# Last down projection by token ranges, its weights kept, result rows turned and stored between products

## The chip, the cores and the metric

The kernel runs on one core of a Trainium2 chip. The metric is the device time of one execution in microseconds; of three executions of the kernel before the median is 2154.48 us (2143.73 to 2165.66). Engine names are those of the profile: PE (matmuls), PEld (its weight loads), DVE, ACT, POOL, and SP, which issues most DMAs.

## The reference

One step of a one-layer decoder for a prompt of 1024 tokens and eight single-token samples, 1032 token columns in all. After the two mixers (attention and a gated recurrence) comes a gated feed-forward layer with a causal convolution of width 3 over tokens:

```python
xn2 = rms_norm(x, norm2_g)
ext = jnp.concatenate([conv_state.astype(xn2.dtype), xn2 @ w_gate], axis=1)
c = conv_b + sum(conv_w[j] * ext[:, j:j + L] for j in range(CONV_W))
x = x + (jax.nn.silu(c) * (xn2 @ w_up)) @ w_down      # w_down: 2816 x 1024
return x, ..., ext[:, -(CONV_W - 1):]                 # y, and the last gate rows
```

The change touches the last quarter of `@ w_down`, the writing of `x` as `y_prompt` (1024 x 1024) and `y_sample` (8 x 1024), and the writing of the last gate rows (`conv_prompt`, `conv_sample`).

## The kernel before

Activations lie with channels on the partitions: `x2` is 128 x 8 blocks x 1032 tokens. Every float32 product is made of three passes in fp32r (`three_pass`, L242): high weight by high activation, high by low, low by high. So each weight block of 128 channels goes through a chain of four: SP loads it into one of two buffers `raw`; ACT copies it to `wh` (high part, L436); DVE subtracts to get `wl` (low part, L488), which counts up `raw_free`; PE may then use it, and SP may load over `raw`. The blocks are numbered (units), and waits are on these counts.

`finish` (L261) does the feed-forward layer in four groups of 6, 6, 6 and 4 blocks of hidden channels. In each group, for each hidden block, PE makes a gate and an up product (L675), DVE and ACT make the convolution, the activation and the hidden block's two parts `hh` and `hl` (L540 to L583; `hid` at L578 reads the up product's banks). Then comes the group's part of the down projection (`down`, L683): for each of the eight output channel blocks all 1032 tokens as three pieces of 344 columns, in three PSUM banks; the second channel block uses three others. DVE adds the result to `x2` (L600). Each engine has its own list of instructions in order, and an instruction that waits holds back all behind it on that engine. Before, the down part is a loop over pairs of channel blocks on all engines (`down_turn`, L464 and L594).

`store_y` (L711) is a block of its own and starts when all engines have ended `finish`. PE turns `x2` back to token rows, nine tiles of 128 tokens (the last has 8) in two halves of four transposes (L729); ACT copies the first half to the store buffer `ys` (L744), DVE the second (L753), and SP stores the tile (L764). `ys` holds three tiles, so tile n waits for the store of tile n-3 to land. Behind the nine tiles PE turns the 22 blocks of the last gate rows (L734), DVE copies them in one instruction (L755), and SP stores them with two DMAs.

Of the kernel before, what the change touches and what calls it, by code (L numbers as in the profile page):

```python
# [10 lines left out]
F32 = mybir.dt.float32  # L11
FR = mybir.dt.float32r
I32 = mybir.dt.int32
ALU = mybir.AluOpType
# [22 lines left out]
def rows(tt):  # L37
    return P if tt < 8 else NS
# [222 lines left out]
def finish(c, io, x_at, o_at):  # L261
# [38 lines left out]
    act_c = at_("act_c", [P, NT], F32, m_at + 6 * row)  # L300
    hid = at_("hid", [P, NT], F32, m_at + 7 * row)
    state_rows = at_("state_rows", [2 * NS, FF], F32, m_at + (KD + 5) * row)

# [9 lines left out]
    bank_free = [c.sem(f"f_bank_free{i}") for i in range(2)]  # L313
    prod = [c.sem(f"f_prod{i}") for i in range(2)]
    win, st_in, st_t, st_s = c.sem("win_out"), c.sem("st_in"), c.sem("st_t"), c.sem("st_s")
    w_v = io["w_in"][0].rearrange("(k p) n -> p k n", p=P)
# [10 lines left out]
    GEND = len(FF_GROUPS) - 1  # L327
    BASE = NM // 2
    cols = lambda t: slice(t * TC, (t + 1) * TC)
    three = lambda x: x.rearrange("p (u t) -> p u t", u=3)  # L330

    with nc.Block() as block:

        @block.sync
        def _(sp):
# [44 lines left out]
            for g, n in enumerate(FF_GROUPS):  # L380
                with sp.Fori(0, n) as i:
                    load(i * 2 + units[g], 0, g_v, i * P + starts[g] * P, KD)
                    load(i * 2 + (units[g] + 1), 1, u_v, i * P + starts[g] * P, KD)
                with sp.Fori(0, KD // 2) as i:
                    for b in range(2):
                        load(i * 2 + (units[g] + 2 * n + b), b, d_v[:, starts[g]:starts[g] + n, :],
                             i * (2 * P) + b * P, n)
            sp.wait_ge(win, 16 * 9)

        @block.scalar  # L390
        def _(act):
# [40 lines left out]

            def high_in_loop(u, b, half):
                act.wait_ge(w_in[b], half * 16 + 16)
                act.wait_ge(prod[b], half + (1 - BASE))
                act.activation(wh[:, b, :, :], raw[:, b, :, :], ACT.Copy).then_inc(hi, 1)  # L436

            def tile(g, i, first):
                h0 = units[g] // 2
                t0 = starts[g]  # L440
                high_in_loop(i * 2 + (units[g] + 1), 1, i + h0)
                if first:
                    high_in_loop(units[g] + 2, 0, h0 + 1)
                    act.wait_ge(inv, 1)
                    act.activation(rs[:, :], acc[:, :], ACT.Sqrt).then_inc(root, 1)
                    act.preload_act_table(ACT.Silu)
                act.wait_ge(bank_free[0], i + (h0 + (2 - BASE)))
                act.activation(tail[:, bass.ds(i + t0, 1), :].rearrange("p a t -> p (a t)"), gate[:, SEQ:2 + NT],
                               ACT.Copy).then_inc(tail_d, 1)
                if not first:  # L450
                    high_in_loop(i * 2 + (units[g] + 2), 0, i + (h0 + 1))
                act.wait_ge(cv, i * 6 + (6 * t0 + 12))
                act.activation(act_c[:, :], act_c[:, :], ACT.Silu).then_inc(act_done, 1)
                act.wait_ge(hid_done, i + (t0 + 1))
                act.activation(hh[:, bass.ds(i, 1), :].rearrange("p a t -> p (a t)"), hid[:, :], ACT.Copy).then_inc(hh_done, 1)

            for g, n in enumerate(FF_GROUPS):
                if g == 0:
                    tile(0, 0, True)
                with act.Fori(1 if g == 0 else 0, n) as i:  # L460
                    tile(g, i, False)
                h1 = units[g] // 2 + n

# [5 lines left out]
                if g < GEND:  # L469
                    with act.Fori(0, KD // 2) as i:  # L470
                        down_turn(i, False)
                else:
                    with act.Fori(0, KD // 2 - 1) as i:
                        down_turn(i, False)
                    down_turn(KD // 2 - 1, True)

        @block.vector
        def _(dve):
# [6 lines left out]

            def low(u, b):
                dve.wait_ge(hi, u + 1)
                dve.tensor_tensor(wl[:, b, :, :], raw[:, b, :, :], wh[:, b, :, :].bitcast(F32), ALU.subtract).then_inc(raw_free, 1)  # L488

# [49 lines left out]

            def tile(g, i, first):  # L540
                h0 = units[g] // 2
# [12 lines left out]
                if not first:  # L554
                    low(i * 2 + (units[g] + 2), 0)
                dve.wait_ge(bank_free[0], i + (h0 + (2 - BASE)))
# [28 lines left out]
            for g, n in enumerate(FF_GROUPS):  # L585
                if g:
                    dve.wait_ge(h_free, g)
                if g == 0:
                    tile(0, 0, True)
                with dve.Fori(1 if g == 0 else 0, n) as i:  # L590
                    tile(g, i, False)
                h1 = units[g] // 2 + n

# [8 lines left out]
                if g < GEND:  # L602
                    with dve.Fori(0, KD // 2) as i:
                        down_turn(i, False)
                else:
                    with dve.Fori(0, KD // 2 - 1) as i:
                        down_turn(i, False)
                    down_turn(KD // 2 - 1, True)

        @block.tensor  # L610
        def _(pe):
# [81 lines left out]
            for g, n in enumerate(FF_GROUPS):  # L693
# [4 lines left out]
                with pe.Fori(1 if g == 0 else 0, n) as i:  # L698
                    for b in range(2):
                        product(i * 2 + (units[g] + b), b, i + h0)  # L700
                with pe.Fori(0, KD // 2) as i:
                    for b in range(2):
                        down(i * 2 + (units[g] + 2 * n + b), b, i + (h0 + n), g, n)
                pe.sem_inc(h_free, 1)

    c.base = t_at
    store_y(c, io, tail, m_at)
    c.base = low0


def store_y(c, io, tail, r_at):  # L711

    nc = c.nc
    ys = c.low("ys", [P, 3, D])
    rows_out = nc.alloc_sbuf_tensor_at("rows_out", [2 + NS, FF], F32, offset=r_at)
    yt, ev_a, ev_v, tail_t, tail_s, tail_out = (c.sem(x) for x in ("yt", "yev_a", "yev_v", "tail_t", "tail_s", "tail_out"))
    out = [c.sem(f"y_out{i}") for i in range(3)]
    with nc.Block() as block:

        @block.tensor  # L720
        def _(pe):
            for tt in range(NTT):
                n = rows(tt)
                for half in range(2):
                    u = 2 * tt + half
                    if u >= 8:
                        pe.wait_ge(ev_v if half else ev_a, (u - 8) // 2 + 1)
                    for j in range(4):
                        mm = pe.transpose(c.psum[0:n, u % 8, j * P:(j + 1) * P], c.x2[:, 4 * half + j, tt * P:tt * P + n], c.ident[:, :])  # L729
                    mm.then_inc(yt, 1)  # L730
            pe.wait_ge(ev_a, 8)
            pe.wait_ge(ev_v, 8)
            for k in range(KF):
                mm = pe.transpose(c.psum[0:10, 2 + k // 4, (k % 4) * P:(k % 4 + 1) * P], tail[:, k, :], c.ident[:, :])  # L734
            mm.then_inc(tail_t, 1)

        @block.scalar
        def _(act):
            for tt in range(NTT):
                n = rows(tt)  # L740
                if tt >= 3:
                    act.wait_ge(out[tt % 3], 16 * (tt // 3))
                act.wait_ge(yt, 2 * tt + 1)
                act.activation(ys[0:n, tt % 3, 0:512], c.psum[0:n, (2 * tt) % 8, :], ACT.Copy).then_inc(ev_a, 1)  # L744

        @block.vector
        def _(dve):
            for tt in range(NTT):
                n = rows(tt)
                if tt >= 3:  # L750
                    dve.wait_ge(out[tt % 3], 16 * (tt // 3))
                dve.wait_ge(yt, 2 * tt + 2)
                dve.tensor_copy(ys[0:n, tt % 3, 512:1024], c.psum[0:n, (2 * tt + 1) % 8, :]).then_inc(ev_v, 1)  # L753
            dve.wait_ge(tail_t, 1)
            dve.tensor_copy(rows_out[:, 0:FF], c.psum[0:10, 2:8, :].rearrange("p b n -> p (b n)")[:, 0:FF]).then_inc(tail_s, 1)  # L755

        @block.sync
        def _(sp):
            for tt in range(NTT):
                n = rows(tt)  # L760
                sp.wait_ge(ev_a, tt + 1)
                sp.wait_ge(ev_v, tt + 1)  # L762
                dst = io["y_prompt"][0, tt * P:tt * P + n, :] if tt < 8 else io["y_sample"][:, 0, :]
                sp.dma_start(dst, ys[0:n, tt % 3, :]).then_inc(out[tt % 3], 16)  # L764
            sp.wait_ge(tail_s, 1)
            sp.dma_start(io["conv_prompt"][0, 0], rows_out[0:2, 0:FF]).then_inc(tail_out, 16)
            sp.dma_start(io["conv_sample"][0, :, 1, :], rows_out[2:10, 0:FF]).then_inc(tail_out, 16)
            for i in range(3):
                sp.wait_ge(out[i], 48)
            sp.wait_ge(tail_out, 32)  # L770

# [1836 lines left out]
```

## Time and profile before

| | |
|---|---|
| three executions | 2143.73, 2154.48, 2165.66 us |
| profiled execution | 2153.18 us, its span 2151.5 us, mean granted TensorE clock 0.955 |
| PE busy | 2005.3 us, 93% of the span |
| DVE, ACT, POOL busy | 860.3 (40%), 573.1 (27%), 155.2 us (7%) |
| last down group, first to last product | 2084.68 to 2130.04 us |
| from there to the end of the span | 21.5 us |

How to read it: times on the axis are microseconds from the start of the span. A matmul is pipelined, so its own duration (0.32 us for 344 columns) overlaps the next one's, and the pace is the distance between starts. "Busy" of PE therefore does not say how fast it goes. The granted clock is given as a share of 2.4 GHz: 1.00, or 0.50 for 1.2 GHz. "A <- B" in the waits says that A waited and B ended the wait. Of the profiled execution's 2153.18 us, 1.7 lie outside its span.

### The profile page before, as it was taken

To read this page: it belongs to the slowest core of one execution; us is meant where nothing else is said; L and a number is where in the kernel's file an instruction comes from. 1 tells how busy PE (TensorE), PEld (TensorE's weight loads), DVE (VectorE), ACT (ScalarE), POOL (GpSimd) and SP (SyncE) were. 2 spreads that over 40 slices of the span, in tenths; PEclk is the share of its full clock that TensorE was granted. 3 is DMA by queue.
4 is the path that set the end of the run, shared out by engine and by line. 5 is a ranking of instruction groups with operands and counts; after the bars stand their busy time and mean duration, and the time that the engine had idled before them with its cause. 6 is when DMAs were issued, how large, how long until landed. Compare 5 with 4: busy or idle time off the path is not lost. (4 is left out here: it accounts for less than half of the span.)

```text
span 2151.5 us, 39896 instructions
## 1 busy us (share of the span) xinstructions
PE 2005.3 (93%) x16434; PEld 1754.7 (82%) x16434; DVE 860.3 (40%) x1666; ACT 573.1 (27%) x1168; POOL 155.2 (7%) x214
## 2 busy tenths in 40 slices
PE   5899899999959699897999999999999999999997
PEld 4767666655645598886888889999999999999997
DVE  6224035555502257731222224454334533542444
ACT  5134146555502123421111112221111211121111
POOL 4000101000030023320000000000000000000000
PEclk8899959999979699977999999999999999999999
DMA  8422443000072611212122114211111111111112
GB/s 237 63 67 95 178 127 91 1 2 2 2 208 101 218 33 33 52 41 58 57 69 67 51 40 117 60 50 44 44 49 49 41 47 49 49 39 51 48 34 96
DMA packets 164656, 148.26 MB, mean 69 GB/s; under 512 B 7681, under 2 KB 152018, under 8 KB 163586
## 3 DMA queue, kind: packets, MB, share of 16 engines
q1 hardware_dynamic: 153444, 123.77, 19.0%
q0 software_dynamic: 6208, 17.67, 3.2%
q10 hardware_dynamic: 4864, 4.84, 0.9%
q8 instruction: 102, 1.67, 0.3%
q14 instruction: 38, 0.31, 0.0%
HBM read 120.54 MB, written 29.99 MB: 70 GB/s over the span
## 5 line engine op out<-in xcount | busy, mean ns | idle before, releaser
L246 PE MATMUL psum<-xgh,t_wh 128*128 128x344 f32 x1056 | 338.0, 320 | 0.0
L247 PE MATMUL psum<-xgl,t_wh 128*128 128x344 f32 x1056 | 337.3, 319 | 0.0
L248 PE MATMUL psum<-xgh,t_wl 128*128 128x344 f32 x1056 | 337.2, 319 | 0.0
L248 PEld LDWEIGHTS psum<-xgh,t_wl 128*128 128x128 f32 x1056 | 198.5, 188 | 0.0
L247 PEld LDWEIGHTS psum<-xgl,t_wh 128*128 128x128 f32 x1056 | 198.3, 188 | 0.1
L246 PEld LDWEIGHTS psum<-xgh,t_wh 128*128 128x128 f32 x1056 | 198.3, 188 | 0.1
L246 PE MATMUL psum<-hh,t_wh 128*128 128x344 f32 x528 | 168.7, 319 | 0.0
L247 PE MATMUL psum<-hl,t_wh 128*128 128x344 f32 x528 | 168.3, 319 | 0.0
L248 PE MATMUL psum<-hh,t_wl 128*128 128x344 f32 x528 | 168.0, 318 | 0.0
L246 PE MATMUL psum<-xh,t_wh 128*128 128x344 f32 x384 | 136.3, 355 | 1.7 <-DVE t_wl L488 1.7
L488 DVE TENSOR_TENSOR t_wl<-t_raw,t_wh 128x1024 fp32r<-128x1024 f32 x100 | 121.9, 1219 | 34.3 <-ACT t_wh L436 29.2
L436 ACT ACTIVATE t_wh<-t_raw 128x1024 fp32r<-128x1024 f32 x75 | 79.2, 1056 | 204.7 <-PE psum L248 204.7
L246 PE MATMUL psum<-wh_n,xh 128*128 128x512 f32 (+3 forms) x288 | 113.0, 392 | 19.5 <-DVE wl_n L850 19.4
L247 PE MATMUL psum<-xl,t_wh 128*128 128x344 f32 x384 | 123.3, 321 | 0.0
L248 PE MATMUL psum<-xh,t_wl 128*128 128x344 f32 x384 | 123.2, 321 | 0.0
L246 PE MATMUL psum<-xh,r_wh 128*128 128x344 f32 x288 | 103.3, 359 | 7.9 <-DVE r_wl L1515 7.9
L247 PE MATMUL psum<-wl_n,xh 128*128 128x512 f32 (+3 forms) x288 | 108.6, 377 | 0.0
L248 PE MATMUL psum<-wh_n,xl 128*128 128x512 f32 (+3 forms) x288 | 108.5, 377 | 0.0
L600 DVE TENSOR_TENSOR x2b<-x2b,psum 128x1032 f32 (+1 forms) x32 | 39.3, 1229 | 163.4 <-PE psum L248 163.4
L248 PEld LDWEIGHTS psum<-hh,t_wl 128*128 128x128 f32 x528 | 99.2, 188 | 0.0
L247 PEld LDWEIGHTS psum<-hl,t_wh 128*128 128x128 f32 x528 | 99.1, 188 | 0.0
L246 PEld LDWEIGHTS psum<-hh,t_wh 128*128 128x128 f32 x528 | 99.1, 188 | 0.0
(420 smaller groups left out, 3664.9 us busy)
## 6 DMA issues: line engine op xcount, KB each, us to landing
t_raw<-in_w_gate SPq DMA_DIRECT2D x22, 512.0 KB, 3.8
t_raw<-in_w_up SPq DMA_DIRECT2D x22, 512.0 KB, 3.8
t_raw<-in_w_down SPq DMA_DIRECT2D x24, 384.0 KB, 3.4
cmp_pages<-in_cache_kv SPq DMA_DIRECT2D x64, 128.0 KB, 2.1
t_raw<-in_w_in SPq DMA_DIRECT2D x16, 512.0 KB, 5.2
raw_n<-in_w_in SPq DMA_DIRECT2D x24, 256.0 KB, 3.5
r_raw<-in_w_in SPq DMA_DIRECT2D x12, 512.0 KB, 3.9
xh_copy<-xh SPq DMA_DIRECT2D x1, 4128.0 KB, 12.6
```

Of the source, the lines that this page charges most:

```text
L246: pe.matmul(out, wh, xh, start=(first and k == 0), stop=False)
L247: pe.matmul(out, wh, xl, start=False, stop=False)
L248: mm = pe.matmul(out, wl, xh, start=False, stop=(last and k == n - 1))
L436: act.activation(wh[:, b, :, :], raw[:, b, :, :], ACT.Copy).then_inc(hi, 1)
L488: dve.tensor_tensor(wl[:, b, :, :], raw[:, b, :, :], wh[:, b, :, :].bitcast(F32), ALU.subtract).then_inc(raw_free, 1)
L600: dve.tensor_tensor(y, y, c.psum[:, 3 * b:3 * b + 3, 0:TC], ALU.add).then_inc(bank_free[b], 1)
```

## The change

- In the last group the eight down products are cut by tokens: range 0 is tokens 0 to 383, range 1 is 384 to 767, range 2 is 768 to 1031. Each range goes over all eight channel blocks, with one PSUM bank a product, four banks in turn. The other four banks are for turning.
- The weights of this group (4 x 128 x 128 a channel block) are loaded and split once, in range 0, and kept: blocks 0 and 1 in `wh` and `wl`, blocks 2 to 7 in `dh` and `dl`, which lie where `xgh` lay. `raw` is used in halves, so that four loads fit.
- In range 0 PE turns the 22 blocks of gate rows between products, four at a time, and ACT copies them. In ranges 1 and 2 PE turns the three token tiles of the range before; ACT and DVE copy them, and SP stores them. Tiles 6, 7 and 8 come after the last product. The block `store_y` is gone; its work stands in `finish`.
- Products 0 to 3 of the group wait for both bank semaphores, the gate's and the up product's.

The diff, cut to its core (`last(...)` picks the kept weights of a block; `NL` is 4; `UL` is the unit number of the first down block):

```diff
+    RANGES = ((0, 384), (384, 768), (768, NT))
+    turns = [[0, 1, 2], [3, 4, 5], [6, 7, 8]]
...
 # SP
+            for d in range(KD):
+                upper = (d // 2) % 2
+                sp.wait_ge(raw_free, UL + d + 1 if d < 2 else UL + d - 1)
+                sp.dma_start(raw[:, d % 2, 4 * upper:4 * upper + NL, :], d_v[:, KF - NL:KF, d * P:(d + 1) * P])...
+            for tt in range(NTT):
+                sp.wait_ge(ev_a, tt + 1)
+                sp.wait_ge(ev_v, tt + 1)
+                sp.dma_start(dst, ys[0:n, tt % 3, :]).then_inc(out[tt % 3], 16)
+                if tt == 2:
+                    sp.wait_ge(tail_s, 6)
+                    sp.dma_start(io["conv_prompt"][0, 0], ...)
+                    sp.dma_start(io["conv_sample"][0, :, 1, :], ...)
...
 # ACT
+            def last_high(d):
+                act.wait_ge((w_up if upper else w_in)[d % 2], ...)
+                act.wait_ge(prod[1 if d >= 2 else d], UL // 2 - BASE + 1)
+                act.activation(last(wh, dh, d), raw[...], ACT.Copy).then_inc(hi, 1)
+            def tail_rows(j):
+                act.wait_ge(tail_t, j + 1)
+                act.activation(rows_out[...], c.psum[0:10, 4 + j % 4, 0:w], ACT.Copy).then_inc(tail_s, 1)
+            def store(tt):
+                if tt >= 3:
+                    act.wait_ge(out[tt % 3], 16 * (tt // 3))
+                act.wait_ge(yt, 2 * tt + 1)
+                act.activation(ys[0:n, tt % 3, 0:512], ...).then_inc(ev_a, 1)
+            for d in range(1, KD):
+                last_high(d)
+                if d >= 2:
+                    tail_rows(d - 2)
+            for tt in range(NTT):
+                store(tt)
...
 # DVE
+            for r, (a, b) in enumerate(RANGES):
+                for ch in range(KD):
+                    n = KD * r + ch
+                    if r == 0 and ch + 1 < KD:
+                        last_low(ch + 1)          # waits for hi, counts up raw_free
+                    dve.wait_ge(dn, n + 1)
+                    dve.tensor_tensor(x2[:, ch, a:b], x2[:, ch, a:b], c.psum[:, n % 4, 0:b - a], ALU.add).then_inc(dn_free, 1)
+                    if r and ch in (3, 5, 7):
+                        store(turns[r - 1][(ch - 3) // 2])
+            for tt in turns[2]:
+                store(tt)
...
 # PE
+            for r, (a, b) in enumerate(RANGES):
+                for ch in range(KD):
+                    n = KD * r + ch
+                    if r == 0:
+                        pe.wait_ge(raw_free, UL + ch + 3)     # low part of block ch
+                    if n >= 4:
+                        pe.wait_ge(dn_free, n - 3)
+                    else:
+                        pe.wait_ge(bank_free[0], UL // 2 - BASE + 1)
+                        pe.wait_ge(bank_free[1], UL // 2 - BASE + 1)
+                    for k in range(NL):
+                        if n == 0:
+                            pe.wait_ge(h_ready, KF - NL + k + 1)
+                        mm = three_pass(pe, c.psum[:, n % 4, 0:b - a], [... hh[:, k, a:b], hl[:, k, a:b]], ...)
+                    mm.then_inc(dn, 1)
+                    if r == 0 and ch >= 2:
+                        turn_tail(ch - 2)         # four transposes (the last time two), then tail_t
+                    if r and ch >= 2:
+                        if ch == 2:
+                            pe.wait_ge(dn_free, KD * r)
+                        turn_y(turns[r - 1][(ch - 2) // 2], ch % 2)
+            pe.wait_ge(dn_free, 3 * KD)
+            for tt in turns[2]:
+                turn_y(tt, 0)
+                turn_y(tt, 1)
```

## Rows read from the trace of the kernel before

**Rows 1.** The windows of the end: us; busy of PE, PEld, DVE, ACT, POOL; clock; DMA.

```profile
2084.68:2130.04 45.36, 45.32 (x290) 45.00 (x288) 19.02 (x17) 8.38 (x8) 0.00 (x0) 1.00 0.10 29
2130.04:2131.59 1.55, 0.00 (x0) 0.03 (x1) 1.23 (x1) 0.00 (x0) 0.00 (x0) 1.00 0.00 0
2131.59:2144.80 13.21, 10.62 (x94) 9.48 (x94) 6.21 (x9) 5.37 (x9) 0.00 (x0) 1.00 0.82 321
2144.80:2151.50 6.70, 0.00 (x0) 0.00 (x0) 3.08 (x1) 0.00 (x0) 0.00 (x0) 0.71 0.11 17
```

**Rows 2.** The chain of waits in order of time, its end: start, us, what.

```profile
2138.29 3.06 DMA out_y_prompt<-ys
2142.21 2.58 PE psum L734 x22
2144.78 0.02 issue
2144.81 3.08 DVE rows_out L755
```

**Rows 3.** PE in order of time, 344 wide and 280 wide: start, us, instruction.

```profile
2126.08 0.32 PE L246 MATMUL psum<-hh,t_wh 128*128 128x344 f32 x1
2129.68 0.32 PE L248 MATMUL psum<-hh,t_wl 128*128 128x344 f32 x1
195.03 0.29 PE L246 MATMUL psum<-wh_n,xh 128*128 128x280 f32 x1
196.84 0.29 PE L248 MATMUL psum<-wh_n,xl 128*128 128x280 f32 x1
```

**Rows 4.** The timeline between the last tile and the down group, PE, DVE, ACT, DVE.

```profile
2084.68 0.32 PE L246 MATMUL psum<-hh,t_wh 128*128 128x344 f32 x1
2084.95 1.23 DVE L578 TENSOR_TENSOR hid<-act_c,psum 128x1032 f32<-128x1032 f32 x1 [1.27 <-PE psum L248]
2086.31 1.07 ACT L455 ACTIVATE hh<-hid 128x1032 f32 x1 [3.89 <-DVE hid L578]
2087.53 1.23 DVE L582 TENSOR_TENSOR hl<-hid,hh 128x1032 f32 x1 [1.35 <-ACT hh L455]
```

**Rows 5.** Groups of instructions: count, busy us, mean ns, idle before and its releaser.

```profile
L2101 DVE TENSOR_TENSOR o_tmp<-rsb,psum 128x384 f32<-128x384 f32 x32 | 17.6, 550 | 1.3 <-ACT rsb L2140 1.1
L850 DVE TENSOR_TENSOR wl_n<-raw_n,wh_n 128x512 fp32r<-128x512 f32 x24 | 16.0, 691 | 29.8 <-ACT wh_n L833 29.6
L833 ACT ACTIVATE wh_n<-raw_n 128x512 fp32r<-128x512 f32 x24 | 14.4, 627 | 31.1 <-DMA raw_n<-in_w_in 29.7 <-PEq L107 1.4
```

**Rows 6.** The timeline of the turning of result tiles.

```profile
2131.59 8.05 PE L729 MATMUL psum<-ident,x2b 128*128 128x128 f32 x72 [1.59 <-PEq L332]
2132.26 0.60 ACT L744 ACTIVATE ys<-psum 128x512 f32<-128x512 f32 x1 [12.38 <-PE psum L729]
2132.70 0.69 DVE L753 COPY ys<-psum 128x512 f32<-128x512 f32 x1 [1.43 <-PE psum L729]
2133.13 0.60 ACT L744 ACTIVATE ys<-psum 128x512 f32<-128x512 f32 x1 [0.28 <-PE psum L729]
```

**Rows 7.** DMA issues (KB, us to landing), SP's timeline, and SP's own waits.

```profile
out_y_prompt<-ys SPq DMA_DIRECT2D x8, 512.0 KB, 3.1
t_raw<-in_w_down SPq DMA_DIRECT2D x8, 256.0 KB, 2.7
2148.20 0.28 SPq L767 DMA_DIRECT2D out_conv_sample<-rows_out  x1
SPq L770 <- DMA out_conv_sample<-rows_out: 2.5, 1, 2.5
```

**Rows 8.** Windows with the granted clock (PEclk): early in the run, and the end.

```profile
118.00:126.00 8.00, 4.54 (x15) 2.48 (x15) 4.76 (x10) 3.74 (x8) 0.00 (x0) 1.00 0.45 125
126.00:130.00 4.00, 3.61 (x12) 2.92 (x13) 1.45 (x6) 1.21 (x6) 1.08 (x2) 0.61 0.16 59
2131.60:2144.80 13.20, 10.61 (x94) 9.47 (x94) 6.21 (x9) 5.37 (x9) 0.00 (x0) 1.00 0.82 321
```

More of the change, by code:

```diff
@@ L301, in finish @@
     hid = at_("hid", [P, NT], F32, m_at + 7 * row)
+    dh = at_("down_high", [P, KD - 2, 4, P], FR, x_at + KD * row)
+    dl = at_("down_low", [P, KD - 2, 4, P], FR, x_at + KD * row + (KD - 2) * 4 * P * 4)
+    ys = at_("ys", [P, 3, D], F32, o_at + 4 * row)
+    rows_out = at_("rows_out", [2 + NS, FF], F32, o_at)
     state_rows = at_("state_rows", [2 * NS, FF], F32, m_at + (KD + 5) * row)
@@ L314, in finish @@
     prod = [c.sem(f"f_prod{i}") for i in range(2)]
+    w_up = [c.sem(f"tw_up{i}") for i in range(2)]
+    dn, dn_free, yt, ev_a, ev_v, tail_t, tail_s, tail_out = (
+        c.sem(x) for x in ("dn", "dn_free", "yt", "yev_a", "yev_v", "tail_t", "tail_s", "tail_out"))
+    out = [c.sem(f"y_out{i}") for i in range(3)]
     win, st_in, st_t, st_s = c.sem("win_out"), c.sem("st_in"), c.sem("st_t"), c.sem("st_s")
@@ L328, in finish @@
     BASE = NM // 2
+    NL = FF_GROUPS[GEND]
+    UL = units[GEND] + 2 * NL
+    RANGES = ((0, 384), (384, 768), (768, NT))
+    turns = [[0, 1, 2], [3, 4, 5], [6, 7, 8]]
     cols = lambda t: slice(t * TC, (t + 1) * TC)
     three = lambda x: x.rearrange("p (u t) -> p u t", u=3)
+    last = lambda ring, kept, d: ring[:, d, 0:NL, :] if d < 2 else kept[:, d - 2, :, :]
     with nc.Block() as block:
@@ L383, in _ @@
                     load(i * 2 + (units[g] + 1), 1, u_v, i * P + starts[g] * P, KD)
[L384 to L387, printed above, removed]
+                if g < GEND:
+                    with sp.Fori(0, KD // 2) as i:
+                        for b in range(2):
+                            load(i * 2 + (units[g] + 2 * n + b), b, d_v[:, starts[g]:starts[g] + n, :],
+                                 i * (2 * P) + b * P, n)
+            for d in range(KD):
+                upper = (d // 2) % 2
+                sp.wait_ge(raw_free, UL + d + 1 if d < 2 else UL + d - 1)
+                sp.dma_start(raw[:, d % 2, 4 * upper:4 * upper + NL, :], d_v[:, KF - NL:KF, d * P:(d + 1) * P])\
+                  .then_inc((w_up if upper else w_in)[d % 2], 16)
+            for tt in range(NTT):
+                n = rows(tt)
+                sp.wait_ge(ev_a, tt + 1)
+                sp.wait_ge(ev_v, tt + 1)
+                dst = io["y_prompt"][0, tt * P:tt * P + n, :] if tt < 8 else io["y_sample"][:, 0, :]
+                sp.dma_start(dst, ys[0:n, tt % 3, :]).then_inc(out[tt % 3], 16)
+                if tt == 2:
+                    sp.wait_ge(tail_s, 6)
+                    sp.dma_start(io["conv_prompt"][0, 0], rows_out[0:2, 0:FF]).then_inc(tail_out, 16)
+                    sp.dma_start(io["conv_sample"][0, :, 1, :], rows_out[2:10, 0:FF]).then_inc(tail_out, 16)
+            for i in range(3):
+                sp.wait_ge(out[i], 48)
+            sp.wait_ge(tail_out, 32)
             sp.wait_ge(win, 16 * 9)
@@ L431, in _, with high_in_loop, tile @@
                 act.activation(gh[:, w, :], x2[:, w, :], ACT.Copy, scale=c.ct[:, 8 + w:9 + w]).then_inc(g_hi, 1)
-            def high_in_loop(u, b, half):
+            def high_in_loop(u, b, half, nk=KD):
                 act.wait_ge(w_in[b], half * 16 + 16)
                 act.wait_ge(prod[b], half + (1 - BASE))
-                act.activation(wh[:, b, :, :], raw[:, b, :, :], ACT.Copy).then_inc(hi, 1)
-            def tile(g, i, first):
+                act.activation(wh[:, b, 0:nk, :], raw[:, b, 0:nk, :], ACT.Copy).then_inc(hi, 1)
+            def tile(g, i, first, nk=KD):
                 h0 = units[g] // 2
@@ L450, in tile @@
                 if not first:
-                    high_in_loop(i * 2 + (units[g] + 2), 0, i + (h0 + 1))
+                    high_in_loop(i * 2 + (units[g] + 2), 0, i + (h0 + 1), nk)
                 act.wait_ge(cv, i * 6 + (6 * t0 + 12))
@@ L459, in _ @@
                     tile(0, 0, True)
-                with act.Fori(1 if g == 0 else 0, n) as i:
+                with act.Fori(1 if g == 0 else 0, n if g < GEND else n - 1) as i:
                     tile(g, i, False)
+                if g == GEND:
+                    tile(g, n - 1, False, NL)
                 h1 = units[g] // 2 + n
@@ L471, in _ @@
                         down_turn(i, False)
-                else:
-                    with act.Fori(0, KD // 2 - 1) as i:
-                        down_turn(i, False)
-                    down_turn(KD // 2 - 1, True)
+            def last_high(d):
+                u = UL + d
+                upper = (d // 2) % 2
+                if upper:
+                    act.wait_ge(w_up[d % 2], 16 * (d // 4 + 1))
+                else:
+                    act.wait_ge(w_in[d % 2], 16 * (UL // 2 + 1 + d // 4))
+                act.wait_ge(prod[1 if d >= 2 else d], UL // 2 - BASE + 1)
+                act.activation(last(wh, dh, d), raw[:, d % 2, 4 * upper:4 * upper + NL, :], ACT.Copy).then_inc(hi, 1)
+            def tail_rows(j):
+                act.wait_ge(tail_t, j + 1)
+                w = min(4, KF - 4 * j) * P
+                act.activation(rows_out[:, 4 * j * P:4 * j * P + w], c.psum[0:10, 4 + j % 4, 0:w], ACT.Copy).then_inc(tail_s, 1)
+            def store(tt):
+                n = rows(tt)
+                if tt >= 3:
+                    act.wait_ge(out[tt % 3], 16 * (tt // 3))
+                act.wait_ge(yt, 2 * tt + 1)
+                act.activation(ys[0:n, tt % 3, 0:512], c.psum[0:n, 4 + 2 * (tt % 2), :], ACT.Copy).then_inc(ev_a, 1)
+            for d in range(1, KD):
[4 more added lines that the diff above has]
+                store(tt)
         @block.vector
@@ L484, in _, with low @@
             dve.tensor_copy(st[:, :, :].rearrange("p k r -> p (k r)"), c.psum[:, 7, 0:KF * 16]).then_inc(st_s, 1)
-            def low(u, b):
+            def low(u, b, nk=KD):
                 dve.wait_ge(hi, u + 1)
-                dve.tensor_tensor(wl[:, b, :, :], raw[:, b, :, :], wh[:, b, :, :].bitcast(F32), ALU.subtract).then_inc(raw_free, 1)
+                dve.tensor_tensor(wl[:, b, 0:nk, :], raw[:, b, 0:nk, :], wh[:, b, 0:nk, :].bitcast(F32), ALU.subtract).then_inc(raw_free, 1)
             def merged_low(ch):
@@ L538, in scale, with tile @@
                 dve.reciprocal(acc[:, :], rs[:, :]).then_inc(inv, 1)
-            def tile(g, i, first):
+            def tile(g, i, first, nk=KD):
                 h0 = units[g] // 2
@@ L554, in tile @@
                 if not first:
-                    low(i * 2 + (units[g] + 2), 0)
+                    low(i * 2 + (units[g] + 2), 0, nk)
                 dve.wait_ge(bank_free[0], i + (h0 + (2 - BASE)))
@@ L589, in _ @@
                     tile(0, 0, True)
-                with dve.Fori(1 if g == 0 else 0, n) as i:
+                with dve.Fori(1 if g == 0 else 0, n if g < GEND else n - 1) as i:
                     tile(g, i, False)
+                if g == GEND:
+                    tile(g, n - 1, False, NL)
                 h1 = units[g] // 2 + n
@@ L604, in _, with last_low, store @@
                         down_turn(i, False)
[L605 to L608, printed above, removed]
+            def last_low(d):
+                upper = (d // 2) % 2
+                dve.wait_ge(hi, UL + d + 1)
+                dve.tensor_tensor(last(wl, dl, d), raw[:, d % 2, 4 * upper:4 * upper + NL, :], last(wh, dh, d).bitcast(F32),
+                                  ALU.subtract).then_inc(raw_free, 1)
+            def store(tt):
+                n = rows(tt)
+                if tt >= 3:
+                    dve.wait_ge(out[tt % 3], 16 * (tt // 3))
+                dve.wait_ge(yt, 2 * tt + 2)
+                dve.tensor_copy(ys[0:n, tt % 3, 512:1024], c.psum[0:n, 5 + 2 * (tt % 2), :]).then_inc(ev_v, 1)
+            for r, (a, b) in enumerate(RANGES):
[9 more added lines that the diff above has]
+                store(tt)
         @block.tensor
@@ L700, in _ @@
                         product(i * 2 + (units[g] + b), b, i + h0)
[L701 to L707, printed above, removed]
-    c.base = low0
[L711 to L770, printed above, removed]
@@ new lines, in _, with turn_tail @@
+                if g < GEND:
+                    with pe.Fori(0, KD // 2) as i:
+                        for b in range(2):
+                            down(i * 2 + (units[g] + 2 * n + b), b, i + (h0 + n), g, n)
+                    pe.sem_inc(h_free, 1)
+            def turn_tail(j):
+                if j >= 4:
+                    pe.wait_ge(tail_s, j - 3)
+                else:
+                    pe.wait_ge(tail_d, KF)
+                for k in range(4 * j, min(4 * j + 4, KF)):
+                    mm = pe.transpose(c.psum[0:10, 4 + j % 4, (k % 4) * P:(k % 4 + 1) * P], tail[:, k, :], c.ident[:, :])
+                mm.then_inc(tail_t, 1)
@@ new lines, in turn_y @@
+            def turn_y(tt, half):
+                n = rows(tt)
+                if tt < 2:
+                    pe.wait_ge(tail_s, 6)
+                else:
+                    pe.wait_ge(ev_v if half else ev_a, tt - 1)
+                for j in range(4):
+                    mm = pe.transpose(c.psum[0:n, 4 + 2 * (tt % 2) + half, j * P:(j + 1) * P],
+                                      x2[:, 4 * half + j, tt * P:tt * P + n], c.ident[:, :])
+                mm.then_inc(yt, 1)
+            for r, (a, b) in enumerate(RANGES):
[5 more added lines that the diff above has]
+                        pe.wait_ge(dn_free, n - 3)
+                    else:
+                        pe.wait_ge(bank_free[0], UL // 2 - BASE + 1)
[3 more added lines that the diff above has]
+                            pe.wait_ge(h_ready, KF - NL + k + 1)
+                        mm = three_pass(pe, c.psum[:, n % 4, 0:b - a],
+                                        [(last(wh, dh, ch)[:, k, :], last(wl, dl, ch)[:, k, :], hh[:, k, a:b], hl[:, k, a:b])],
+                                        first=(k == 0), last=(k == NL - 1))
+                    mm.then_inc(dn, 1)
[5 more added lines that the diff above has]
+                        turn_y(turns[r - 1][(ch - 2) // 2], ch % 2)
```

## The prediction

> **What bounds the kernel now.** I read the windows over the end first [rows 1]. From 2084.68 to 2130.04 us, the last down group, PE is busy 45.32 of 45.36 us, DVE 19.02 and ACT 8.38: the products set the pace and the work on their weights lies beside them. From 2130.04 to 2151.50 us no product runs: 21.5 us, 1.0% of the span. The chain of waits [rows 2] gives what fills it: turning of result tiles, a store that must land (3.06 us) before its buffer is used again, the turning of 22 conv blocks (2.58), one copy of them (3.08), the last DMA. So the change can take no more than part of 21.5 us, and it pays for that with whatever it puts into a stretch that PE bounds.
>
> **Length of a product.** The 288 matmuls stay and so does their total of columns, but they are cut 384, 384 and 264 wide. Pitches in the trace [rows 3]: 344 wide, 23 steps in 3.60 us, 0.1565 each; 280 wide, 14 steps in 1.81 us, 0.1293. A line through both puts 384 at 0.1735 and 264 at 0.1225. A product of one channel (12 matmuls) is then 2.08 us in ranges 0 and 1, 1.47 in range 2, all of them 45.1 us: the widths change nothing.
>
> **Start of the group.** Before, the first down product waits for the gate banks alone and starts at 2084.68 [rows 4]. After, it waits also for the second bank semaphore, which follows the hidden product on DVE (2084.95 + 1.23 = 2086.18): start about 2086.23. Its first three blocks take 9 x 0.1735 = 1.56 us, to 2087.79, since a channel has a third of the columns. The fourth needs DVE's `hl`, done at 2087.53 + 1.23 = 2088.76; before, three times the columns covered that wait. The product ends at 2088.81 + 0.52 = 2089.33. The next low part stands behind `hl` on DVE, 0.69 us for 128x512 [rows 5], so product 1 starts at 2089.50. Waits of 1.55 + 1.02 + 0.17: 2.7 us.
>
> **The order on ACT in range 0.** This step decides. ACT's list is: high part of channel d, `tail_rows(d-2)`, high part of d+1. `tail_rows(0)` waits for the first conv turning, which PE issues behind product 2. High part 3 stands behind that wait on ACT, low part 3 on DVE waits for high part 3, and product 3 on PE for low part 3. From channel 3 on all is in series: product 2.08; from the start of four transposes to the start of the copy 0.67 (2131.59 to 2132.26), copy of 512 columns 0.60 [rows 6]; high part 0.63, low part 0.69 [rows 5]; two handovers of some 0.04 (the trace has 0.02 at the end of the chain [rows 2], 0.13 and 0.15 between DVE and ACT [rows 4]; I take the lower, as these waits too are on constants outside a loop). Period 4.75 us. PE's own work in it is 2.08 and four transposes at 0.117 (22 took 2.58 [rows 2]), 2.55. Stall 2.20 us, for channels 3 to 7: 11.0 us. Bounds: nothing, if the list ran ahead; 12 with handovers of 0.15. I take 11.0, as each term has its row. The loads are not late: four halves of the weight buffer are filled ahead, and each of the other four has more than a period against 2.7 us to landing for 256 KB [rows 7].
>
> **Work put between products.** 22 conv transposes, 2.58 us, and 11 half tiles of four transposes ahead of the last product's end: eight run in 0.87 us (2132.26 to 2133.13 [rows 6]), a half tile in 0.44, together 4.8. This is PE time in a stretch that PE bounds, paid in full: 7.4 us. ACT's copy (0.60), DVE's copy (0.69 [rows 6]) and DVE's addition of 384 columns (0.55 [rows 5]) lie beside some 2.5 us of PE a channel: nothing, and if that cover went, DVE would add 1.24 us a channel. SP issues six of the nine stores in ranges 1 and 2, some 5 us apart, against 3.1 us to landing for 512 KB [rows 7]: hidden. The two conv DMAs stand in SP's queue behind the third store and ahead of the fourth, long before the end; POOL has no part in this.
>
> **The new end.** Products end at 2129.84 + 2.7 + 11.0 + 7.4 = 2151.0 (before, the last one's pitch ended at 2129.68 + 0.16 [rows 3]). The last addition, 264 columns, 0.42 by the slope between the 384 and 512 rows [rows 5], lies beside the second half of tile 5; PE may turn tile 6 at 2151.7. DVE's copy of tile 5 stands behind that addition: done 2152.35, DMA at 2152.44. Tiles 6 and 7 follow by 0.87 us, their DMAs at 2153.6 and 2154.5. Tile 8 needs tile 5's buffer: landed 3.1 us after issue, 2155.5, copy 0.69, DMA at 2156.3. The landing of so small a store is bounded by the last DMA before (issued 2148.20, 0.28, then a wait of 2.5 [rows 7], 2.8 in all) and by 3.1 for 512 KB; I take 2.8, the nearer in size: 2159.1, and 0.5 to the end of the span as before (2151.5 less 2151.0). New span 2159.6; from the products' end 8.6 us, where it was 21.7: 13.1 us gained.
>
> **Sum.** -13.1 + 2.7 + 11.0 + 7.4 = +8.0 us. The profiled execution took 2153.18, 1.3 under the median of 2154.48. Forecast 2161, +0.3%.
>
> **The clock in the stalled stretch.** Each period has about 2.2 us without PE work. The trace has both outcomes [rows 8]: after 8 us with 15 matmuls, PE busy 4.54, the granted clock, 1.00 until then, averaged 0.61 over the next 4 us, so it had gone from 2.4 to 1.2 GHz in part of them; but at the end 94 transposes and no other PE work, busy 10.61 of 13.20 us, left it at 1.00. Here there would be 12 matmuls and four transposes in 4.75 us, denser than the stretch ahead of that fall, so I take the full clock.
>
> The Trainium skill, TensorE: Matmul & The Clock Gate, Part 4 (PE-mode transpose), says that transposes do not count as PE work for the clock. By it the stalled stretch is emptier than I count and rival 2 would be the likeliest, 2174; the row of 94 transposes at 1.00 does not agree with it, and the sum above stays by the row.
>
> **Rivals.**
> 1. *No series.* PE's own 2.55 us sets range 0: 11.0 us less, 2150. For it: ACT (0.63 + 0.60) and DVE (0.69 + 0.55) each fit well inside 2.55. Against: one list in order, with the wait ahead of the high part. Chance 0.13.
> 2. *Slower: the clock falls in range 0.* Place: channels 3 to 7. Price: at half the clock PE's 2.55 us of a period double at most, 5 x 2.55 = 12.8 us: 2174, +0.9%. It decides (over 1%, 2176 and more) if the low clock also takes one product of range 1, 2.1 us more. For it: the fall to 0.61; against: the fuller stretch here, and ranges 1 and 2 have no gaps. Chance 0.14.
> 3. *Faster by over 1%.* At best, with no stall and no start wait, it is 13.1 - 7.4 = 5.7 us less, 2147; over 1% would need 21.5, the whole end. Chance of 2147 or less 0.05.
>
> **How the numbers follow.** The forecast has 0.65, the rivals 0.13, 0.14 and 0.05, and 0.03 is for what no row shows. About 1% is what a measurement of this kernel can tell from no change: the three runs shown go from 2143.73 to 2165.66, -10.8 to +11.2 around their median. That spread around the forecast is 2150 to 2172; rival 1 less 4 us of it, and rival 2 with one more, give 2146 to 2175, which leaves some 0.15 out. Inside 1% (2133 to 2176) lie all cases but the upper edges of rival 2 and of the spread: slower 0.08, faster 0.02, same 0.90.
>
> **What would show it.** In the changed profile: PE stalls of about 2.2 us before products 3 to 7 of range 0, released by DVE's low part, which waited for ACT, which waited for PE; a period near 4.75 us there, then 2.1 us without gaps in range 1; the first product some 1.5 us later; the products' end 21 us later on the axis, and under 9 us from there to the end; the clock at 1.00 until then. I am wrong if range 0 runs at 2.6 us a channel (rival 1), if the clock there reads below 1.00 (rival 2), or if ranges 1 and 2 show waits for PSUM or for the stores' buffers.

## The result and the profile after

The changed kernel takes 2169.9 us (median of 20 runs, 2160.04 to 2177.44), the kernel before 2156.61 us (20 runs, 2143.73 to 2165.66): ratio 1.0061, 95% interval 1.0048 to 1.0075, about 13 us slower. The profiled span is 2164.4 us. The forecast was 2161 in a range of 2146 to 2175, no change at the 1% bound.

Executions also differ ahead of the change: on the axes of the profiled ones the last up product ends between 2084 and 2091 us. So the kernels are best compared from that point on. From the timelines, in us, one profiled execution of each kernel: A is the start of the last up matmul, B that of the last down matmul, C the end of the span. The rows below the second are the experiments of the next section.

| kernel | A | B | C | A to B | B to C | A to C |
|---|---|---|---|---|---|---|
| before | 2084.52 | 2129.68 | 2151.54 | 45.16 | 21.86 | 67.02 |
| changed | 2084.34 | 2156.65 | 2164.44 | 72.31 | 7.79 | 80.10 |
| high parts first | 2091.24 | 2146.07 | 2153.88 | 54.82 | 7.81 | 62.63 |
| idle matmuls | 2088.94 | 2154.73 | 2162.52 | 65.79 | 7.80 | 73.59 |
| idle transposes | 2084.83 | 2150.62 | 2158.43 | 65.78 | 7.81 | 73.60 |
| up banks later | 2087.79 | 2159.69 | 2167.49 | 71.90 | 7.80 | 79.70 |
| three pieces first | 2087.17 | 2139.47 | 2147.27 | 52.30 | 7.80 | 60.11 |
| stores last | 2084.29 | 2134.34 | 2151.93 | 50.04 | 17.59 | 67.63 |
| all of it | 2090.80 | 2143.10 | 2150.79 | 52.30 | 7.69 | 59.99 |

The end became 14.1 us shorter and the products 27.2 us longer: +13.1, close to the difference of the medians (13.3).

These are windows of the changed kernel in the form of [rows 1]: the start with products 0 and 1, products 2 to 7 of range 0, range 1, range 2, and the end.

```profile
2084.50:2091.22 6.72, 4.77 (x26) 4.20 (x25) 4.22 (x5) 2.11 (x3) 0.00 (x0) 1.00 0.13 39
2091.22:2123.54 32.32, 22.71 (x95) 19.18 (x95) 6.34 (x11) 5.53 (x10) 0.00 (x0) 0.74 0.06 17
2123.54:2142.90 19.36, 19.36 (x123) 19.15 (x121) 5.78 (x11) 2.17 (x4) 0.00 (x0) 1.00 0.14 55
2142.90:2156.80 13.90, 13.90 (x120) 13.90 (x119) 5.41 (x11) 1.80 (x3) 0.00 (x0) 1.00 0.34 122
2156.80:2164.40 7.60, 3.41 (x30) 2.72 (x28) 3.19 (x5) 1.78 (x3) 0.00 (x0) 1.00 0.56 211
```

Before, PE was busy all through the products. Now range 0 has PE busy 22.71 of 32.32 us, at a mean granted clock of 0.74. Ranges 1 and 2 are full, at 1.00. Behind the products 7.6 us are left. Of the chain there, [rows 2], the turning and the copy of the gate rows are gone, and one wait for a store remains, the last tile's.

Four of the waits in the end of the changed kernel, by engine, line and releaser (total us, times, longest):

```profile
ACT rows_out L521 <- PE psum L796: 30.2, 6, 5.9
DVE down_low L671 <- ACT down_high L516: 23.9, 5, 5.8
PE psum L246 <- DVE down_low L671: 9.6, 5, 1.9
PE psum L246 <- DVEq L640: 1.6, 1, 1.6
```

It is a circle: ACT's copy of gate rows waits for PE, DVE's low part for ACT's high part, PE for the low part, five times. The rows of the first period (from the start of one product to that of the next), PE first, then ACT, then DVE; "..." marks rows left out:

```profile
2086.30 0.41 PE L246 MATMUL psum<-hh,t_wh 128*128 128x384 f32 x1 [1.65 <-DVEq L640]
2088.42 0.44 PE L246 MATMUL psum<-hh,t_wh 128*128 128x384 f32 x1 [0.30 <-DVE hl L642]
...
2093.30 0.60 PE L796 MATMUL psum<-ident,gate_tail 128*10 128x128 f32 x4
2095.82 0.48 PE L246 MATMUL psum<-hh,down_high 128*128 128x384 f32 x1 [1.92 <-DVE down_low L671]
```

```profile
2093.94 0.59 ACT L521 ACTIVATE rows_out<-psum 10x512 f32<-10x512 f32 x1 [5.80 <-PE psum L796]
2094.43 0.61 ACT L516 ACTIVATE down_high<-t_raw 128x512 fp32r<-128x512 f32 x1
```

```profile
2095.08 0.69 DVE L671 TENSOR_TENSOR down_low<-t_raw,down_high 128x512 fp32r<-128x512 f32 x1 [3.11 <-ACT down_high L516]
```

Product 2 ends, four transposes start at 2093.30, the copy starts at 2093.94 (0.64 later, 0.67 forecast), high part 3 at 2094.43, low part 3 at 2095.08, product 3 at 2095.82. High part 3 starts 10.1 us after A and does not lack its data: in the first experiment high parts 2, 3 and 4 run in a row from 3.2 us after A. It stands in the list behind the copy. The first two PE rows answer to [rows 4]: product 0 starts at 2086.30 behind the up product's banks, and waits once more, until 2088.42, for DVE's `hl`.

The five periods as windows, each from the start of a product to the next (2 to 3, ..., 6 to 7):

```profile
2091.22:2095.82 4.60, 2.68 (x17) 2.26 (x16) 1.30 (x3) 1.11 (x2) 0.00 (x0) 1.00 0.19 57
2095.82:2102.09 6.27, 4.35 (x16) 3.88 (x16) 1.16 (x3) 1.11 (x2) 0.00 (x0) 0.73 0.14 42
2102.09:2108.39 6.30, 4.38 (x16) 3.54 (x16) 1.16 (x3) 1.11 (x2) 0.00 (x0) 0.73 0.00 0
2108.39:2114.25 5.86, 3.94 (x16) 3.10 (x16) 1.15 (x3) 1.11 (x2) 0.00 (x0) 0.62 0.01 3
2114.25:2121.23 6.98, 5.06 (x16) 4.20 (x16) 1.16 (x3) 1.11 (x2) 0.00 (x0) 0.59 0.00 0
```

The first period runs at 1.00 and takes 4.60 us. In the next four the granted clock averages 0.59 to 0.73, and they take 5.86 to 6.98 us. The pace of the matmuls in the timeline shows the two levels: starts 0.17 us apart in product 2, and 0.32 us apart in product 3:

```profile
2091.57 0.34 PE L248 MATMUL psum<-hh,down_low 128*128 128x384 f32 x1
2091.74 0.34 PE L246 MATMUL psum<-hh,down_high 128*128 128x384 f32 x1
...
2097.07 0.52 PE L247 MATMUL psum<-hl,down_high 128*128 128x384 f32 x1
2097.39 0.52 PE L248 MATMUL psum<-hh,down_low 128*128 128x384 f32 x1
```

So the clock falls to 1.2 GHz and comes back. What PE did before the first fall: 12 matmuls and four transposes, then nothing for 1.9 us.

### The profile page after: what moved, and what is told of

Its sections match the earlier page's. It is cut to its first block, busy times and chain, and to the rows that moved or that the text cites. A ratio compares the mean times of both kernels' runs of the same rounds, so it can differ in the third digit from the quotient of the medians.

```text
span 2164.4 us, 39784 instructions
## 1 busy us (share of the span) xinstructions
PE 2011.3 (93%) x16434; PEld 1759.5 (81%) x16434; DVE 855.5 (40%) x1681; ACT 572.5 (26%) x1174; POOL 155.4 (7%) x214
## 4 chain that ended last, share of the span: by engine, by line
PE 53%; DVE 0%; DMA 0%; ACT 0%; issue 0%; SPq 0%; DVEq 0%
PE psum L246 16%; PE psum L248 16%; PE psum L247 16%; PE psum L720 5%; DMA state_rows<-in_state_conv 0%; PE psum L806 0%; PE psum L796 0%; DVE down_low L671 0%; ACT down_high L516 0%; DMA out_y_prompt<-ys 0%; PE psum L699 0%; PE psum L756 0%; DVE ys L679 0%; DVE hl L642 0%; DVE hid L638 0%
## 5 line engine op out<-in xcount | busy, mean ns | idle before, releaser
L246 PE MATMUL psum<-hh,t_wh 128*128 128x344 f32 (+2 forms) x456 | 146.0, 320 | 2.0 <-DVEq L640 1.6
L247 PE MATMUL psum<-hl,t_wh 128*128 128x344 f32 (+2 forms) x456 | 145.4, 319 | 0.0
L248 PE MATMUL psum<-hh,t_wl 128*128 128x344 f32 (+2 forms) x456 | 145.1, 318 | 0.0
L548 DVE TENSOR_TENSOR t_wl<-t_raw,t_wh 128x1024 fp32r<-128x1024 f32 (+1 forms) x93 | 112.9, 1215 | 33.7 <-ACT t_wh L469 28.6
L469 ACT ACTIVATE t_wh<-t_raw 128x1024 fp32r<-128x1024 f32 x68 | 71.3, 1049 | 179.5 <-PE psum L248 179.5
L247 PE MATMUL psum<-xl,r_wh 128*128 128x344 f32 x288 | 95.8, 333 | 0.0
L248 PE MATMUL psum<-xh,r_wl 128*128 128x344 f32 x288 | 95.8, 333 | 0.0
L450 ACT ACTIVATE t_sg<-psum 128x344 f32<-128x344 f32 x48 | 22.0, 458 | 251.1 <-PE psum L720 251.1
L246 PEld LDWEIGHTS psum<-hh,t_wh 128*128 128x128 f32 x456 | 85.6, 188 | 2.7 <-issue 1.9
```

Source lines behind the costliest of these rows:

```text
L246: pe.matmul(out, wh, xh, start=(first and k == 0), stop=False)
L247: pe.matmul(out, wh, xl, start=False, stop=False)
L248: mm = pe.matmul(out, wl, xh, start=False, stop=(last and k == n - 1))
L450: act.activation(sg[:, n % 4, :], c.psum[:, 2 * (n % 4), 0:TC], ACT.Sigmoid).then_inc(sig, 1)
L469: act.activation(wh[:, b, 0:nk, :], raw[:, b, 0:nk, :], ACT.Copy).then_inc(hi, 1)
L548: dve.tensor_tensor(wl[:, b, 0:nk, :], raw[:, b, 0:nk, :], wh[:, b, 0:nk, :].bitcast(F32), ALU.subtract).then_inc(raw_free, 1)
```

## The experiments

Each ratio is to the kernel before, run again beside the experiment.

**High parts first.** One order on ACT is altered.

```diff
             for d in range(1, KD):
                 last_high(d)
-                if d >= 2:
-                    tail_rows(d - 2)
+            for j in range(KD - 2):
+                tail_rows(j)
```

> The changed kernel with one order altered: ACT makes all seven high parts of the last group before it copies the first turned gate rows. Theory A (the copy of gate rows stands ahead of the next high part, so product, turning, copy, high part and low part run in series, and the stalls lower the clock): no stall ahead of products 3 to 7 of range 0, a period of about 2.55 us there at a clock of 1.00, the five periods 12.8 us long where they were 30.0, and a time about 17 us below the changed kernel, 2153, ratio to before 0.998. Theory B (the high parts are late because their loads or DVE's additions are late): the stalls stay, with other releasers, a period of 3.5 us or more and a time of 2162 or more.

Measured: 2151.85 us, ratio to before 0.9982 (0.9962 to 1.0002). Products 2 to 7 of range 0:

```profile
2098.10:2112.97 14.87, 14.87 (x97) 14.00 (x95) 6.34 (x11) 4.72 (x8) 0.00 (x0) 1.00 0.12 37
```

```profile
ACT rows_out L521 <- PE psum L796: 7.7, 5, 1.9
ACT down_high L516 <- DMA t_raw<-in_w_down: 4.7, 3, 2.6
```

PE is busy without a gap, at 1.00; the turnings start 2.52 us apart in the timeline. ACT still waits 7.7 us for turnings and 4.7 us for loads, but DVE's low parts no longer wait for ACT, nor PE for them. A to C is 17.5 us shorter than in the changed kernel. Theory B falls: the loads and additions were early enough. One order in one engine's list is the whole difference between a slower kernel and one no slower than before (the interval just includes 1).

**Idle matmuls in the stalls.** The order on ACT is the changed kernel's.

```diff
+                    if r == 0 and ch >= 3:
+                        if n >= 4:
+                            pe.wait_ge(dn_free, n - 3)
+                        for _ in range(10):
+                            pe.matmul(c.psum[:, n % 4, 0:b - a], last(wh, dh, ch - 1)[:, 0, :], hh[:, 0, a:b], start=True, stop=True)
                     if r == 0:
                         pe.wait_ge(raw_free, UL + ch + 3)
```

> The changed kernel with its order on ACT kept, and ten idle matmuls, 384 wide, put on PE ahead of the wait of each of products 3 to 7 of range 0; they write the bank that the product then starts afresh, so they compute nothing. Theory A (of the 30.0 us that five channels took, 23 are the series and 7 are the low clock that the stalls bring): the clock stays at 1.00, the periods fall to about 4.6 us, the time falls by about 7 us against the changed kernel, to 2163, ratio to before 1.003. Theory C (the periods are long for another reason, such as handovers or instruction supply): no fall, or a longer period, ratio 1.006 or more.

Measured: 2161.33 us, ratio 1.0022 (1.0004 to 1.0040). Four periods, and the start of two of them in PE's timeline:

```profile
2100.41:2119.28 18.87, 18.16 (x104) 16.28 (x105) 4.63 (x9) 4.43 (x8) 0.00 (x0) 1.00 0.05 15
```

```profile
2100.41 0.45 PE L246 MATMUL psum<-hh,down_high 128*128 128x384 f32 x1 [0.18 <-DVE down_low L671]
2105.13 0.45 PE L246 MATMUL psum<-hh,down_high 128*128 128x384 f32 x1 [0.18 <-DVE down_low L671]
```

The period is 4.72 us at a clock of 1.00: the series itself, where the forecast had 4.75. Adding work to PE, 50 matmuls without use, makes the kernel 6.5 us faster from A to C (80.10 to 73.59). The medians agree with it: the ratio is 1.0022 against 1.0061, with intervals apart. So of the 17.5 us, 6.5 were the clock and 11.0 (73.59 - 62.63) the series. Theory C falls.

**Idle transposes in the stalls.** The same place, with

```diff
+                        for x in range(16):
+                            pe.transpose(c.psum[:, n % 4, (x % 4) * P:(x % 4 + 1) * P], hh[:, x % 4, 0:P].bitcast(F32), c.ident[:, :])
```

> The same with 16 idle transposes of 128x128 in place of the ten matmuls, about 1.8 us in each stall. Theory A1 (transposes keep the clock up as the 94 at the end of the kernel before did): as with the matmuls, clock 1.00, period about 4.6 us, 2163, ratio 1.003. Theory A2 (transposes do not count as work for the clock): the clock in range 0 stays below 1.00 and the period at 6 us or more, ratio 1.006 or above.

Measured: 2162.95 us, ratio 1.0036 (1.0019 to 1.0054). Four periods, and the group of idle transposes:

```profile
2096.31:2115.18 18.87, 18.16 (x128) 16.61 (x128) 4.63 (x9) 4.43 (x8) 0.00 (x0) 1.00 0.05 15
```

```profile
L817 PE MATMUL psum<-ident,hh 128*128 128x128 f32 x75 | 9.0, 273 | 0.0
```

The clock is 1.00, the period 4.72 us and A to C 73.60, as with matmuls. In this kernel 16 float32 transposes in each stall keep the clock up as ten matmuls do, as the 94 of [rows 8] had suggested.

**Up banks later.** The wait for the up product's banks stands ahead of product 3 alone.

```diff
                         pe.wait_ge(bank_free[0], UL // 2 - BASE + 1)
-                        pe.wait_ge(bank_free[1], UL // 2 - BASE + 1)
+                        if n == 3:
+                            pe.wait_ge(bank_free[1], UL // 2 - BASE + 1)
```

> The changed kernel, with the wait for the up product's banks put ahead of product 3, whose bank is one of them, and not of products 0 to 2. Theory A (behind that wait stands the one for the last hidden block's low part, so the first wait hides in the second): the first product starts near 2084.5, 1.8 us earlier, its fourth block still waits for the low part and product 1 starts at the same 2089.05 within 0.1; time as the changed kernel, ratio 1.006. Rival D (the bank wait is paid on its own): product 1 starts 1.6 us earlier and the time falls by 1.6 us, ratio 1.0053.

Measured: 2168.0 us, ratio 1.0062 (1.0039 to 1.0086). PE's timeline, the first matmul of product 0, that of its fourth block, and the second block of product 1:

```profile
2087.95 0.34 PE L246 MATMUL psum<-hh,t_wh 128*128 128x384 f32 x1
2091.86 0.45 PE L246 MATMUL psum<-hh,t_wh 128*128 128x384 f32 x1 [2.19 <-DVE hl L642]
...
2093.22 0.52 PE L246 MATMUL psum<-hh,t_wh 128*128 128x384 f32 x1
2093.54 0.52 PE L247 MATMUL psum<-hl,t_wh 128*128 128x384 f32 x1
```

The first product starts 0.16 us after the last up matmul instead of 1.96, and then waits 2.19 us for `hl`. From A to the fourth block it is 4.07 us, in the changed kernel 2088.42 - 2084.34 = 4.08. The wait hid wholly in the next one; rival D falls. The 0.4 us by which A to C is shorter lie behind the fourth block, where the clock fell at other places. One of them tells more: behind the wait of 2.19 us, with only matmuls ahead of it, starts are 0.32 us apart in product 1, and the granted clock averages 0.69 from 2091.86 to 2094.66. So one stall was followed by a fall before any transpose of the group had run. Two of the five periods (from 2100.82 and from 2111.69) ran at 1.00 and took 4.72 us each, the length of the series with nothing put into the stall.

**Three pieces first.** High parts first, and channel 0 for all three ranges at the start.

```diff
+    ORDER = [(0, 0), (1, 0), (2, 0)] + [(r, ch) for r in range(3) for ch in range(1, KD)]
...
+            for k in range(NL):
+                pe.wait_ge(h_ready, KF - NL + k + 1)
+                for r, (a, b) in enumerate(RANGES):
+                    mm = three_pass(pe, c.psum[:, r, 0:b - a],
+                                    [(last(wh, dh, 0)[:, k, :], last(wl, dl, 0)[:, k, :], hh[:, k, a:b], hl[:, k, a:b])],
+                                    first=(k == 0), last=(k == NL - 1))
```

> The reordered kernel of the first experiment (all high parts first), and channel 0 done for all three token ranges together at the start, block by block, so that its first three blocks have all 1032 columns; ranges 1 and 2 then leave channel 0 out. Theory A (the cut by tokens took from the start of the group the columns that had covered the wait for the hidden block's low part and for the second weights): PE has no gap over 0.3 us between the last up product and the end of the products; the stretch from the last up product to the end of the span, 62.5 us in the reordered kernel and 66.8 before, becomes 59.9 or so; ratio to before 0.997. Rival E (the weights of channel 1 or 2 are now late, or the additions of the three pieces hold the banks): the gap only moves behind channel 0, 62 us, ratio 0.998.

Measured: 2150.04 us, ratio 0.9970 (0.9959 to 0.9980), 0.3% faster than before, by more than its interval. The start (channel 0 in all ranges, then channels 1 and 2 of range 0) and the end:

```profile
2087.32:2097.00 9.68, 9.68 (x62) 9.68 (x61) 6.71 (x10) 4.42 (x7) 0.00 (x0) 1.00 0.28 81
2139.50:2147.30 7.80, 3.53 (x31) 2.85 (x29) 3.18 (x5) 1.78 (x3) 0.00 (x0) 1.00 0.54 206
```

PE has no gap; it is busy up to the end of the products. A to B is 52.30 where it was 54.82: 2.5 us, the size of the start waits. Rival E falls. (The 66.8 us of the expectation for the kernel before count from its first down matmul; from A they are 67.02.)

**Stores last.** High parts first, with the turning and storing of all nine tiles behind the last product (PE's part is shown; DVE's copies move in the same way).

```diff
-                    if r and ch >= 2:
-                        if ch == 2:
-                            pe.wait_ge(dn_free, KD * r)
-                        turn_y(turns[r - 1][(ch - 2) // 2], ch % 2)
             pe.wait_ge(dn_free, 3 * KD)
-            for tt in turns[2]:
+            for tt in range(NTT):
```

> The reordered kernel, with the turning and storing of all nine result tiles put back behind the last product, as it was before the change; the gate rows are still turned in range 0. It shows what the storing between products is worth by itself. Theory A (the turning costs PE the same 4.9 us wherever it stands, and the stores, 512 KB each at one every 1.3 us, take the time at the end): products end 4.9 us earlier, the end from there grows from 7.6 to about 16 us, the stretch from the last up product to the end is 66 us where it was 62.5, ratio to before 0.9995. Rival F (the interleaving gains nothing, since the tiles turned between products cost PE what they save): 62.5 us or less, ratio 0.998 or below.

Measured: 2157.43 us, ratio 0.9999 (0.9990 to 1.0008). The end, and its waits:

```profile
2134.40:2151.90 17.50, 10.41 (x74) 9.02 (x73) 6.64 (x10) 5.37 (x9) 0.00 (x0) 0.87 0.67 249
```

```profile
ACT ys L528 <- DMA out_y_prompt<-ys: 7.4, 6, 3.6
DVE ys L679 <- DMA out_y_prompt<-ys: 6.4, 6, 3.1
```

Products end 4.8 us earlier and the end is 17.6 us, 9.8 us longer. Six copies on each of ACT and DVE wait for a store to land (7.4 and 6.4 us in total), and from 2138 to 2150 us the DMA engines are busy for 0.92 of the time. So the storing between products is worth 5.0 us net from A to C, 1.5 more than expected, because I had set the end at 16. Rival F falls. The mean clock of 0.87 comes of a fall (0.50 from 2145 to 2147 us) among transposes alone, behind a wait of PE of 2.7 us.

**All of it.** Three pieces first, with a fourth store buffer (`tt % 4` for `tt % 3`).

> The kernel with three pieces first, and a fourth store buffer, so that the last tile no longer waits for the store of tile 5. Theory A: the last copy starts some 0.5 us earlier and the stretch from the last up product to the end is 59.4 us; ratio to before 0.9965, the lowest of all. Rival G (the last store's landing is set by the stores of tiles 6 and 7 ahead of it, not by its copy): nothing, as with three pieces first alone.

Measured: 2150.4 us, ratio 0.9972 (0.9946 to 0.9997). The issue of the last store with four buffers, and with three:

```profile
2147.61 0.30 SPq L414 DMA_DIRECT2D out_y_sample<-ys  x1
```

```profile
2144.48 0.30 SPq L414 DMA_DIRECT2D out_y_sample<-ys  x1
```

Counted from B it is issued at 4.51 us instead of 5.01, yet B to C falls only from 7.80 to 7.69. Rival G holds: the store is issued earlier and the end hardly moves. What the windows of both kernels show is that the DMA engines are full, at some 400 GB/s, from about 2.4 to 6.4 us after B, which is the time that the three stores of 512 KB ahead need at that pace; which store landed last they do not show. The best version is three pieces first, with or without the fourth buffer.

## Why the prediction was right or wrong

**The end.** Forecast -13.1, measured -14.1 (21.86 to 7.79 from B to C). Its order was right: tile 8 waits for tile 5.

```profile
2157.48 0.69 DVE L679 COPY ys<-psum 128x512 f32<-128x512 f32 x1
2158.24 2.38 SPq L413 DMA_DIRECT2D out_y_prompt<-ys  x3
2160.91 0.68 DVE L679 COPY ys<-psum 8x512 f32<-8x512 f32 x1 [0.69 <-DMA out_y_prompt<-ys]
2161.66 0.30 SPq L413 DMA_DIRECT2D out_y_sample<-ys  x1
```

```profile
out_y_prompt<-ys SPq DMA_DIRECT2D x8, 512.0 KB, 2.7
```

Tile 5's store, issued at 2158.24, lets the last copy start at 2160.91, 2.67 us later; I had used the 3.1 us of [rows 7]. The group's median is now 2.7. Most of the rest of the 1.0 us lies behind the last issue: 2.78 us to the end of the span, where the forecast had 2.8 for the landing and 0.5 more.

**The start.** Forecast +2.7. Product 1 starts 4.71 us after A (2089.05), where 0.16 + 2.08 would do: +2.5. The sum held, its parts less well: the bank wait was 1.80 us for 1.55, the wait for `hl` 0.47 for 1.02, and the 0.17 for the next low part did not occur. As the bank wait hides in the one for `hl`, only the end of `hl` mattered. Three pieces first gave the 2.5 us back.

**The series on ACT.** Forecast 4.75 us a channel and 11.0 us of stall. At full clock a period is 4.72 and the series costs 11.0. The mechanism held. That the size held to the tenth is in part luck, for two misses cancel: in the experiment with idle matmuls a product behind a wait takes 2.20 us instead of 2.08, and the high part starts 0.49 us after the copy's start instead of 0.60.

**Work between products.** Forecast 7.4. High parts first leaves A to B 9.7 us longer than before; less 2.5 for the start, 7.2.

**The clock in the stalled stretch.** This is the step that failed: "denser than the stretch ahead of that fall, so I take the full clock". The clock averaged 0.59 to 0.73 in four of five periods, for 6.5 us. The two rows that I compared had shown both outcomes, and I took the more favourable on a count of instructions. By busy time the stretch was no denser than the one ahead of that fall: 2.55 of 4.75 us against 4.54 of 8.00. Rival 2, with 0.14, is what happened, at half of its price: 6.5 us where its bound was 12.8, since the clock was low for part of the time only. The sum with it is 8.0 + 6.5, less 1.0 at the end and 0.4 at the other steps, 13.1. The forecast of 2161 is 8.9 us short: 5.1 of them are these terms, and 3.4 come from counting from 2153.18, the profiled execution, where the median of 20 runs is 2156.61. The time stayed inside the range because that was wide: the spread of the three runs alone took it to 2172.

Rival 2 did not come true for the reason that I had weighed beside it. The Trainium skill, TensorE: Matmul & The Clock Gate, Part 4 (PE-mode transpose), says that the full clock does not engage for transposes, as they do not count as PE-busy in the same way. This case's traces differ from it for float32 transposes: 16 in each stall kept the clock at 1.00, as idle matmuls did. The fall came from the stalls; with the up banks later it came behind a stall before any transpose of the group had run.

**No gain over 1%.** Rival 3's best case was 5.7 us below the kernel before. The last version has 59.99 us from A to C against 67.02, 7.0 less: that case, and for the most part the 1.0 us by which the end came out shorter. Rival 1, at 2150, is near the kernel with high parts first (2151.85 us): its price was right, its condition was not met.

## What to carry to other kernels

When work is put into the gaps of another loop, read each engine's list from the top: a copy that waits for the next engine must stand behind what that engine needs first. A stall in the middle of dense matmuls can cost more than its length, because the clock may fall with it: here 11.0 us of series brought 6.5 us of low clock. Price it with both clocks and look at the granted clock per period. Work moved out of an exposed end into a stretch bound by PE pays only the difference: here 9.8 us of end against 4.8 us of PE.

## What was not expected of the hardware

Ten matmuls without use in each stall made the kernel faster by 6.5 us from the last up product on. With five stalls of 1.9 us, 12 matmuls and four transposes between them, the granted clock fell from 2.4 to 1.2 GHz in part of each of the last four periods; with the up banks later, one stall of 2.19 us was followed by such a fall.
